# Sixteen of the 64 key logits summed by ScalarE's accumulator in a decoder step with sparse attention

**Profiler page.** The page is one execution under the profiler, slowest core; times in us unless marked ns, Lnnn a source line. Parts: engine busy times, 40 slices in busy tenths (PEclk is TensorE's granted clock), DMA queues, the critical chain, the costliest instruction groups (busy, mean ns, idle before and its releaser), DMA issues. The chain is left out here.

```text
span 1503.2 us, 20865 instructions
## 1 busy us (share of the span) xinstructions
PE 1425.7 (95%) x8219; PEld 1121.6 (75%) x8219; DVE 1052.6 (70%) x1684; ACT 546.1 (36%) x838; POOL 592.7 (39%) x415
## 2 busy tenths in 40 slices
PE   4998999999999999999899899899998999999998
PEld 2333578877888875436666565689998999999998
DVE  1256788989836898999996997657779755774221
ACT  1332655335712331122112234543364444453111
POOL 2000465454379855543345776122304454320000
PEclk8998999999999999999999999999999999999999
DMA  9997254232257988878458766432422323312222
GB/s 342 370 380 245 87 95 106 92 95 74 71 183 245 286 254 284 284 213 271 126 168 278 256 212 217 144 119 85 126 71 71 107 78 97 113 43 78 79 91 84
DMA packets 156930, 248.75 MB, mean 165 GB/s; under 512 B 11965, under 2 KB 104909, under 8 KB 156571
## 3 DMA queue, kind: packets, MB, share of 16 engines
q1 hardware_dynamic: 131742, 164.22, 34.1%
q0 software_dynamic: 23104, 76.16, 16.1%
q10 hardware_dynamic: 1989, 7.07, 1.2%
HBM read 237.58 MB, written 10.20 MB: 165 GB/s over the span
## 5 line engine op out<-in xcount | busy, mean ns | idle before, releaser
L2782 POOL TENSOR_TENSOR w_lo<-w_raw,w_hi 128x1024 fp32r<-128x1024 f32 x65 | 171.5, 2638 | 221.4 <-ACT w_hi L1330 221.1
L696 PE MATMUL ps<-bh,wqr 128*128 128x288 f32 x936 | 205.3, 295 | 4.2 <-DVE wqr L1940 2.0
L2849 POOL DMA_INDIRECT kv<-cache_v,idxT x128 | 138.6, 1083 | 96.6 <-PE ps L1108 45.7
L1330 ACT ACTIVATE w_hi<-w_raw 128x1024 fp32r<-128x1024 f32 (+1 forms) x88 | 91.3, 1037 | 227.3 <-PE ps L647 148.1
L2837 POOL DMA_INDIRECT kv<-cache_k,idxT x128 | 138.6, 1083 | 86.7 <-DVE kprod L2475 54.6
L696 PEld LDWEIGHTS ps<-bh,wqr 128*128 128x128 f32 x936 | 155.5, 188 | 5.0 <-DVE wqr L1940 3.9
L647 PE MATMUL ps<-h_hi,w_hi 128*128 128x512 f32 x352 | 139.3, 396 | 2.1 <-POOL w_lo L2782 2.1
L647 PE MATMUL ps<-h_hi,w_lo 128*128 128x512 f32 x352 | 137.4, 390 | 0.0
L647 PE MATMUL ps<-h_lo,w_hi 128*128 128x512 f32 x352 | 137.2, 390 | 0.0
L712 PE MATMUL ps<-a_hi,wqr 128*128 128x288 f32 x704 | 122.3, 295 | 0.0
L696 PE MATMUL ps<-bl,wqr 128*128 128x288 f32 x384 | 113.2, 295 | 0.0
(11 more groups left out here) (513 smaller groups left out, 3190.6 us busy)
## 6 DMA issues: line engine op xcount, KB each, us to landing
w_raw<-w_ffn_in SPq DMA_DIRECT2D x56, 512.0 KB, 11.8
wq<-w_ffn_in SPq DMA_DIRECT2D x40, 512.0 KB, 3.6
wn<-w_in SPq DMA_DIRECT2D x36, 512.0 KB
qb<-q_scratch SPq DMA_DIRECT2D x64, 256.0 KB
ring<-w_ffn_in SPq DMA_DIRECT2D x28, 512.0 KB
w_raw<-w_ffn_out SPq DMA_DIRECT2D x24, 512.0 KB, 9.8
wq<-w_ffn_out SPq DMA_DIRECT2D x20, 512.0 KB
ring<-w_ffn_out SPq DMA_DIRECT2D x14, 512.0 KB
```

Source lines behind the costliest of these rows:

```text
L696: mm = pe.matmul(ps[:, bank + m, 0:HALF], w[:, k, m * P:(m + 1) * P], b[:, j, k, :], start=(j in (0, 1, 5) and k == 0 and fst), stop=(k == ...
L1330: act.activation(w_hi[:, slot, 0:n], w_raw[:, slot, 0:n], ACT.Copy).then_inc(S_("hi_ready"), 1)
L2782: pool.tensor_tensor(w_lo[:, slot, 0:n], w_raw[:, slot, 0:n], w_hi[:, slot, 0:n].bitcast(F32), ALU.subtract)\
L2849: pool.indirect_dma_start(kv[:, V_SLOT[j % 3] + a // 2, a % 2, :], None, rows[1], bass.IndirectOffsetOnAxis(ap=idxT[:, j % 2, t:t + 1], ax ...
```

**Timings so far.**

| what | value |
|---|---|
| time, median of 3 | 1493.34 us (1490.46 to 1495.22) |
| profiled execution, its own time | 1504.95 us |
| its span | 1503.2 us |
| TensorE (PE) busy | 1425.7 us, 95% |
| VectorE (DVE) busy | 1052.6 us, 70% |
| ScalarE (ACT) busy | 546.1 us, 36% |
| GpSimd (POOL) busy | 592.7 us, 39% |
| mean granted TensorE clock | 0.983 |

**Task.**

```python
def sample_sparse_attention(q, k, v, qi, ki, wi, page_table, pool_k, pool_v, pool_ik):
    ...
        idx, valid = select_keys(index_scores(qis, wis, ki_all), qpos, n_past + T)
        ...
        k_sel = jnp.where(in_past, pool_k[phys, off], ks[nidx])
        v_sel = jnp.where(in_past, pool_v[phys, off], vs[nidx])
        return gathered_attention(qs, k_sel, v_sel, valid)

def gathered_attention(q, k_sel, v_sel, valid):
    logits = jnp.einsum('thd,tkhd->thk', q, k_sel).astype(jnp.float32) * (HEAD_DIM ** -0.5)
    ...
```

**Patch.** For the sixteen keys of `ACT_KEYS` VectorE still multiplies, but into a buffer of its own, `kprod_a`, laid over `sgb`. ScalarE then runs 16 activations (`Copy`, in place, 128 x 64) for each such key, whose accumulator gives the sum for `G`, in two halves of eight. The first eight of these keys (6 to 20) are summed behind the `w_hi` splits of units 51 to 66, half a key behind each; key 31 ahead of the evacuations of g = 0, keys 33, 35 and 38 ahead of those of g = 1, and keys 50, 53, 56 and 59 ahead of those of g = 3. As there is one buffer, VectorE's multiply for such a key waits until ScalarE has summed the one before. VectorE's own keys no longer go through `logits_ready`; it adds their count at the end.

```diff
--- before.py
+++ after.py
@@ -213,9 +213,11 @@
         (newrel,), e_ = place(used["dpt"][0], [("newrel", (P, IH, NS), F32)])
         (newsum,), e_ = place(e_, [("newsum", (P, NS), F32)])
         assert e_ <= lookups + 4672
+        (kprod_a,), _ = place(m2 + 24576 + 4096 + 8192 + 4096, [("kprod_a", (P, 2, DA), F32)])
         (kv, G, qb, kprod, sgb, U_s, nlog), _ = place(m2, [
             ("kv", (P, KV, 2, DA), F32), ("G", (P, 16, NS), F32), ("qb", (P, 4, DA), F32), ("kprod", (P, 2, DA), F32),
             ("sgb", (P, 2, NT), F32), ("U_s", (P, KC, NSEQ, CW - 1 + NEW), F32), ("nlog", (NS, H, NS), F32)])
+        assert used["kprod_a"][0] == used["sgb"][0] and used["kprod_a"][1] <= used["sgb"][1]
         (L, zq), e_ = place(used["qb"][0], [("L", (NS, H, TOPK_S + NS), F32), ("zq", (P, 4, 2, 56), F32)])
         assert e_ <= used["sgb"][0]
         (zq2,), e_ = place(used["nlog"][0], [("zq2", (P, 4, 2, 56), F32)])
@@ -367,6 +369,12 @@
         KEYS += [UA] + [UA + n for n in range(4)] + [UA + 4 + n * 2 // 5 for n in range(10)] + [UA + 9 + n // 2 for n in range(6)]
         KEYS += [UA + 12 + n * 2 // 5 for n in range(10)]
         KEYS += [UA + 16 + n // 4 for n in range(NS - len(KEYS))]
+
+        ACT_KEYS = (6, 8, 10, 12, 14, 16, 18, 20, 31, 33, 35, 38, 50, 53, 56, 59)
+        SUM_AT = {}
+        for key in ACT_KEYS[:8]:
+            u = max(KEYS[key] + 3, max(SUM_AT, default=0) + 1)
+            SUM_AT[u], SUM_AT[u + 1] = (key, 0), (key, 1)
 
         def keys_at(first, last):
 
@@ -1447,6 +1455,18 @@
             def hi(u):
 
                 split_hi(u, u % 2, n=usize(u), k=u // 2)
+                if u in SUM_AT:
+                    key_sums(*SUM_AT[u])
+
+            def key_sums(n, c):
+
+                act.wait_ge(S_("kv_used"), n + 1)
+                for h in range(H):
+                    part = kprod_a[:, c, h * HD:(h + 1) * HD]
+                    link(act.activation(part, part, ACT.Copy, accum_out=G[:, c * H + h, n:n + 1]))
+                if c == 1:
+                    settle()
+                    act.sem_inc(S_("logits_ready"), 1)
 
             def sample_norm(n):
 
@@ -1670,6 +1690,9 @@
                     act.wait_ge(S_("pscore_used"), 24)
                 if g == 0:
                     act.wait_ge(S_("rcol_ready"), 1)
+                for n_ in {0: (31,), 1: (33, 35, 38), 3: (50, 53, 56, 59)}.get(g, ()):
+                    for c in range(2):
+                        key_sums(n_, c)
                 for b in range(4):
                     if b < 3:
                         act.wait_ge(S_("nat_done"), 3 * g + b + 1)
@@ -2471,12 +2494,16 @@
                 j = n % 4
                 dve.wait_ge(S_(f"kv_in{n % KV}"), 32 * (n // KV + 1))
                 dve.wait_ge(S_(f"qb{j}"), 16 * (n // 4 + 1))
-                dve.wait_ge(S_("logits_ready"), n + 1)
+                if n in ACT_KEYS:
+                    dve.wait_ge(S_("logits_ready"), ACT_KEYS.index(n) + 1)
+                    dve.tensor_tensor(kprod_a[:, :, :], kv[:, n % KV, :, :], qb[:, j, :].unsqueeze(1).to_broadcast([P, 2, DA]), ALU.mult)\
+                        .then_inc(S_("kv_used"), 1)
+                    return
+                settle()
                 dve.tensor_tensor(kprod[:, :, :], kv[:, n % KV, :, :], qb[:, j, :].unsqueeze(1).to_broadcast([P, 2, DA]), ALU.mult)\
                     .then_inc(S_("kv_used"), 1)
                 dve.wait_ge(S_("kv_used"), n + 1)
-                dve.tensor_reduce(G[:, :, n],
-                                  kprod[:, :, :].rearrange("p c (h d) -> p (c h) d", h=H), AX.X, ALU.add).then_inc(S_("logits_ready"), 1)
+                link(dve.tensor_reduce(G[:, :, n], kprod[:, :, :].rearrange("p c (h d) -> p (c h) d", h=H), AX.X, ALU.add))
 
             def keys(first, last):
 
@@ -2587,6 +2614,8 @@
             late = keys_at(UA + 12, UM + NATIVE)
             for n in late:
                 key_logits(n)
+            settle()
+            dve.sem_inc(S_("logits_ready"), NS - len(ACT_KEYS))
             prompt_qk(0)
             dve.wait_ge(S_("ring_used"), N_RING + NB)
             link(dve.memset(U_p[:, :, 0:CW - 1], 0.0))
```

**Estimate beforehand.** The prediction took TensorE, 95% busy, to bound the kernel. Its terms, -4.4 - 1.5 + 4.6 - 1.5, summed to about -3 us, hence 1490.5 us, between 1484 and 1498 us.

**After the run.** New time over old: 1.0036, so close to no change.

| | before | after |
|---|---|---|
| median | 1494.51 us | 1498.41 us |
| lowest to highest | 1488.97 to 1498.05 us | 1494.01 to 1503.54 us |
| ratio, 95% interval | | 1.0036 (1.0025 to 1.0047) |
| span of the profiled execution | 1503.2 us | 1499.2 us |

The change makes the kernel slower by 0.36%, or 5.4 us by the ratio (the two medians lie 3.9 us apart).

What follows compares the result with a forecast made beforehand.

Steps and rivals of the forecast that it cites:

- 5.9 us gained at the transposes of G and behind them: At and behind the transposes of G: TensorE's wait of 4.4 us goes, and 1.5 us more later.
- one new wait: At unit 64, VectorE's key 20 multiply waits for key 18's sum: 3.6 us stall, perhaps 1 us at units 66 and 67.
- The 1 us that it allowed at units 66 and 67: Feed-forward units 66 and 67, behind the unit 64 stall: perhaps 1 us more of TensorE stall.
- 1.5 us off for weight waits just behind: Just behind the stall at unit 64: some 1.5 us of it comes back in waits for weights.
- all of TensorE's 4.4 us ahead of the transposes of G go: Behind the keys: 5 us of the last eight reductions' 9.8 us reach u_pair, so TensorE's 4.4 us wait goes.
- 1.5 us more later: Behind the transposes of G, where VectorE is nearly full: 1 to 2 us more gained, entered as 1.5 us.
- The price of a sum: ScalarE's accumulating activation of 64 columns: about 0.34 us, so 5.5 us for one key.
- counter-case: Last key groups: 64 columns cost ScalarE as much as 128, evacuations late, gain gone, 1498 us; slower by over 0.3%: 0.17.

**Why the prediction was wrong.**

The prediction expected the kernel about 3 us faster: 5.9 us gained at the transposes of G and behind them, against 3.1 us lost at one new wait. It became slower.

**The main cause.** The kernel became 5.4 us slower since VectorE, which makes the low parts of TensorE's weights in these units, has to wait for ScalarE ahead of key 20: the one product buffer is still being summed for key 18. It stood 4.5 us, and with it all that follows in its order: the low part of weight unit 64 and the adds that empty the PSUM tiles (where TensorE's sums lie) for that unit. TensorE waited 4.1 us there in place of 0.9, then ran nearly 5 us at half its clock. With key 20 alone given back to VectorE the kernel took 1493.1 us, ratio 1.0005 in place of 1.0036, that is 4.6 us less. With all sixteen sums left on ScalarE and a second buffer it took 1492.9 us, ratio 1.0000. So it is the wait, not ScalarE's work.

**That new wait.** The prediction had its mechanism, its place and nearly its length: it put unit 64's start at 547.8 us and the stall at 3.6 us. Measured: the low part ended at 548.6 us, TensorE started at 549.85 us, and the stall was 4.1 us, 3.2 more than before. The prediction let unit 64 start right behind its low part and left out VectorE's two adds behind it, 1.3 us, which come last; TensorE for its part arrived 1.6 us later than it assumed. What the term also left out is the clock behind the wait: granted 0.54 from 550 to 555 us, 13 matmuls in place of 23, about 2.2 us. The 1 us that it allowed at units 66 and 67 didn't come; TensorE didn't wait there.

**A second wait was missed.** The prediction gave the early sums no other price. ScalarE's half key stands ahead of the high part of the activations, which VectorE waits for ahead of their low part and the low part of unit 58's weights, and TensorE waited 1.6 us there, where it had not waited before. With the high part made ahead of the sums, and two buffers, that wait was gone.

**Nothing came back behind the stall.** The prediction took 1.5 us off for weight waits just behind. At the second group of the projection TensorE waited 0.8 us for weights in the kernel after and 2.8 us in the second profile of before, but that is no refund: with the early keys alone on ScalarE and the same stall the wait was 3.2 us, with the late keys alone and no stall it was 0.7 us. In the three traces where it was under 1 us, the first profile of before among them, matmuls just ahead of it had run at half the clock. In sum the early side cost 7.3 us by that group in the trace (1.8 + 3.3 + 2.2) and 8.2 us by the run with keys 6 to 20 only on ScalarE (1501.9 us, ratio 1.0055, interval 1.0034 to 1.0076), against 3.1 us in the prediction.

**The gain was too large.** The prediction let all of TensorE's 4.4 us ahead of the transposes of G go, and 1.5 us more later. With only the eight late keys on ScalarE the kernel took 1492.0 us, ratio 0.9994 (0.9981 to 1.0006), less than 1 us below the kernel before and not told from it. Three things were mis-sized:

- The 4.4 us were read from one execution. A second profile of the same kernel has 2.8 us there.
- 2.3 us of them are not VectorE's to give. In all five runs with the late keys on ScalarE the wait is 2.30 us: VectorE's norm of the queries then waits 0.8 to 1.7 us for ScalarE's root, ScalarE makes it behind its activation into `sgb`, and that one waits for a product of TensorE. So 2.1 us of the wait could go in the first profile and 0.5 us in the second. From the second group of the projection to the transposes the kernel after did take 3.5 us less than the second profile of before (131.4 against 134.9 us), but 3.0 us of these are two stretches that before ran at half the clock.
- The time saved earlier on VectorE went into its other waits. The first four of the late reductions (4.9 us) bought a longer wait ahead of the indexer scores, 5.4 us in the kernel after and 2.9 in the second profile of before, since these need products of TensorE. The last four (4.9 us) ran into the transfers: VectorE waited 3.4 us in the kernel after for query rows and keys (1.06 + 0.33 and 0.60 + 1.37), and 3.7 us for query rows with the late keys alone. Before, its own pace of 2.5 us a key had hidden them.

**Which step turned the sign.** Either miss is enough. With the gain at the 0.9 us of the late keys alone, the predicted cost of 3.1 us makes a loss of 2.2 us; with the cost at the 8.2 us of the early keys alone, the predicted gain of 5.9 us leaves a loss of 2.3 us.

**The price of a sum.** It was estimated at 0.34 us, 5.5 us a key, from activations of 128 columns; measured 0.24 us, 3.9 us a key. The prediction's counter-case, ScalarE too slow to keep up, did not come true: ScalarE was fast enough and the kernel still became slower. The Trainium skill, page "VectorE: DVE Perf Modes", section on the TRN2 errata, gives a ScalarE operation from SBUF to SBUF 224 cycles and one per column at 1.2 GHz, so 240 ns for 64 columns; the trace agrees, 0.24 us for one activation.

**The sum, redone.** From the ratios: the buffer wait with its tail costs 4.6 us (1.0036 to 1.0005), and what is left of the change without it, the wait at unit 58 against the late gain, comes to 0.7 us or nothing (1.0005, its interval holding 1). The two halves measured alone, 8.2 us lost and 0.9 us gained, don't add up to the 5.4 us of the whole, but their intervals allow it. What stays open is why two buffers with the high part ahead of the sums gained 5 us over two buffers alone, 0.9966 against 1.0000, where the wait it removed is 1.6 us.

**What to carry to other kernels.**

Before work is moved to an idle engine, follow the handshake it adds: a single buffer puts the other engine's queue position into the program order of the first, and everything behind that multiply, here a weight split and the adds that free PSUM, both of which the bound engine needs, inherits the wait; a second buffer of 4 KB a partition removed it. Put borrowed work behind what others wait for, not ahead of it. Time saved on an engine reaches the bound engine only up to its next wait for something else, so list that engine's other suppliers (here query rows, and ScalarE's root that hangs on TensorE's own product) before counting it, and read a wait that carries the sum in more than one execution. Before a gain between two traces is put down to a change, compare the granted clock in the stretch.

**What the runs showed of the hardware that was not expected.**

- A stall cost more than itself: behind TensorE's idle 4.1 us the granted clock was 0.54 for a window of 5 us (0.66 with the early keys alone), and 1.00 again in the next. The transposes of G took 1.91 us behind waits of 2.30 us, in five runs; behind those of 2.76, 3.49 and 4.44 us they took 3.38, 3.59 and 3.41 us.
- The same wait did not always bring the clock down. Ahead of the transposes of `L` TensorE waited 1.70 us in the kernel after and 1.71 us with the late keys alone; the clock behind it was 0.58 in the first (window below, as above: busy us of PE, PEld, DVE, ACT and POOL with counts, clock, DMA share, GB/s) and 1.00 in the second. That made the 99 matmuls behind the transposes of G 3.3 us longer than in the second profile of before, at an equal wait. How much of it the change causes is not shown.

```profile
745.00:750.00 5.00, 4.97 (x30) 4.08 (x31) 4.66 (x16) 2.01 (x4) 0.00 (x0) 0.58 0.24 82
```

- ScalarE's activation with the accumulator: activation 0.24 us and read of the accumulator 0.19 us overlap, so that a pair of 64 columns follows another every 0.24 us.
- One execution of the kernel before had a span of 1503.2 us and another 1491.0 us; by 722 us the two traces differ by 1.3 us, by 974 us by 10 us.
